# A mixer block on eight cores: one written table of 1821 steps in place of an order merged from weighted lists

### What is the reference?

```python
def reference(x, norm_in_g, w_in, pool_w, ..., w_out, norm_out_g):   # x (4, 4096, 1024) float32
    u = rms_norm(h, norm_in_g[l])
    proj = jnp.einsum('bsd,de->bse', u, w_in[l])                     # 1024 -> 4096
    pool_x, pool_z, m_x, m_z = jnp.split(proj, [D_POOL, 2 * D_POOL, 2 * D_POOL + D_MLSTM], axis=-1)
    y_pool = pool_mixer(pool_x, pool_w[l], pool_scale[l]) * jax.nn.silu(pool_z)   # centred means of 2/4/8/16, 4 groups
    y_m = mlstm_branch(m_x, conv_w[l], conv_b[l], w_q[l], w_k[l], w_v[l], w_gates[l],
                       b_gates[l], mh_norm_w[l], skip_w[l]) * jax.nn.silu(m_z)    # conv 5, 4 heads, chunks of 128, both directions
    y = jnp.concatenate([y_pool.astype(h.dtype), y_m.astype(h.dtype)], axis=-1)
    h = h + jnp.einsum('bse,ed->bsd', y, w_out[l])                   # 2048 -> 1024
    return rms_norm(h, norm_out_g)
```

### What was edited?

`order()` returns one written table of the same kinds of steps instead of merging lists. Besides the table: the store of tile 29's scores has a semaphore of its own (`srst29`), so that its store need not be in order with the others; the first part of the projection (`mxh`) waits for the rounded weights it reads; and a tile buffer's release waits also for `mx` of block 0 in block 2. What each step issues is unchanged.

```diff
-def merged(*lists):
-
-    placed = []
-    for n, elements in enumerate(lists):
-        total = sum(w for w, _ in elements) or 1.0
-        at = 0.0
-        for j, (w, steps) in enumerate(elements):
-            placed.append((at / total, n, j, steps))
-            at += w
-    placed.sort(key=lambda p: p[:3])
-    return [s for p in placed for s in p[3]]
-
-
...
-def scan_list(d, T, kv=()):
-
-    upd = T != (31 if d == 0 else 16)
-    out = [(0.6, [("S", 0, T), ("srst", T)])] + list(kv) if d == 0 else []
-
-    def u(h):
-        return [("U", d, T, h), ("X", d, T, h)] if upd else []
-
-    def cb(h):
-        return [("cb", d, T, h)] if upd else []
-
-    def ev(j):
-        return [("hf", T, j)] if d == 0 else [("ho", T, 2 * j), ("ho", T, 2 * j + 1)]
-
-    out.append((0.8, [("B", d, T, 0)]))
-    out.append((1.4, [("dn", d, T, 0)] + u(0)))
-    out.append((1.4, ev(0) + cb(0) + u(1)))
-    out.append((0.8, cb(1) + [("B", d, T, 1)]))
-    out.append((1.4, [("dn", d, T, 1)] + u(2)))
-    out.append((1.4, ev(1) + cb(2) + u(3)))
-    out.append((0.1, cb(3) + ([("hfst", T)] if d == 0 and T < 30 else [])))
-    return out
-
-
-def b_list(b):
-
-    out = [(2.0, [("gate", b), ("gb1", b)]), (3.5, [("gexp", b), ("gln", b)])]
...
-def scan_blocks():
-
-
-    def spread(start, length, elements):
-        total, at, out = sum(w for w, _ in elements), 0.0, []
-        for w, steps in elements:
-            out.append((start + length * at / total, steps))
-            at += w
-        return out
-
-    scan, gates, fill, tiles = [], [], [], []
-    for i in range(4):
-        b = 4 + i
-        gates += spread(i - 0.25, 0.2, [(1.0, [("gate", b), ("gb1", b)]), (1.0, [("gexp", b), ("gln", b)]),
-                                        (1.0, [("gc", b), ("gz", b)]), (1.0, [("gx", b)])])
-        elements = kv_list(4 * b)
-        for T in range(4 * b, 4 * b + 4):
-            elements += scan_list(0, T, kv_list(T + 1) if T % 4 != 3 else ())
-        scan += spread(i, 1.0, elements)
-        if i < 3:
-            fill += spread(i - 0.2, 1.0, a_list(b + 1))
-        if i < 2:
-            tiles += spread(i - 0.2, 0.85, x_list([x for x in range(4 * b + 9, 4 * b + 13) if x < 32]))
-    fill += spread(2.8, 1.1, [(0.0, [("ldu", 14)])] + bulk_list(15)[:4] + bulk_list(14)[:8] + bulk_list(15)[4:])
...
+ORDER = """
+xdma.0 xdma.1 xdma.2 gdiag xstat.0 xdma.3 bdt.0 xdma.4 cd.0 bdt.8 cd.1 grow.0 bdt.16 xstat.1 wmx.0 bdt.1 bdt.9 grow.1 warm.3 bdt.17 xstat.2 bdt.2
+xstat.3 fold.0 bdt.10 uTa.0 wmx.1 bdt.18 xdma.5 xT.0 fold.1 bdt.3 fold.2 xT.1 xdma.6 fold.3 wmx.2 xT.2 xstat.4 fold.4 bdt.11 bdt.19 bdt.4 wca.0 uTa.2
+bdt.12 bdt.20 xT.3 cd.2 warm.4 bdt.5 xdma.7 uTa.4 xdma.8 xT.4 bdt.13 xn.0 bdt.21 mxh.0 bdt.6 xstat.5 xn.1 fold.5 edge.0 xn.2 uTd.1 bdt.14 bdt.22 xn.3
+mxh.1 fold.6 xn.4 wcp.2 wcd.1 uTd.3 mxh.2 mx.0.0 bdt.7 mx.0.1 xstat.6 mxh.3 cd.3 xstat.7 mx.0.2 conv.0.0 conv.0.1 cd.4 bdt.15 mxh.4 xT.5 xn.5 xn.6
+mx.0.3 wmx.3 wcp.3 mxh.5 fold.7 bdt.23 xstat.8 xn.7 uTd.5 foldev cd.5 mx.0.4 mx.0.5 xdma.9 cd.6 cd.7 xT.6 xstat.9 mxh.6 uTa.6 conv.0.2 conv.0.3 xn.8
...
+dn.0.19.0 X.0.19.0 qst.5 mx.6.0 U.0.19.0 cb.0.18.3 vt.20.1 B.0.19.0 hf.19.0 cb.0.19.0 gln.5 mx.6.1 xstat.31 va1.21 q.5.7 U.0.19.1 X.0.19.1 xn.29
+mx.6.2 cb.0.19.1 gz.5 va1.22 gc.5 U.0.19.2 gx.5 va1.23 S.0.20 B.0.19.1 vt.21.0 xtr.29 mx.6.3 cTa.21 edge.7 cT.20 U.0.19.3 hfst.19 dn.0.19.1 X.0.19.2
+cT.21 vt.21.1 hf.19.1 cb.0.19.2 cTd.20 X.0.19.3 cTd.22 X.0.20.0 cT.22 B.0.20.0 dn.0.20.0 hf.20.0 U.0.20.0 conv.6.0 conv.6.1 X.0.20.1 xn.30 wld.out.0
+cb.0.19.3 X.0.20.2 U.0.20.1 vt.22.0 wld.out.1 mx.6.4 U.0.20.2 mx.6.5 U.0.20.3 xn.31 cb.0.20.0 conv.6.2 conv.6.3 X.0.20.3 S.0.21 dn.0.20.1 cb.0.20.1
...
+U.1.27.2 hn.28 cb.1.27.0 hT.28 dn.1.27.1 wo.29.1 ymt.28 X.1.27.2 ho.27.2 ho.27.3 U.1.27.3 band.13.2 ldc.25 ldct.25 rs.26 oo.29.1 ldh.25 cb.1.27.1
+mz.12.0 ldh.24 X.1.27.3 px.24.1 X.1.26.0 dn.1.26.0 ym.27 mz.12.1 osq.29 cb.1.27.2 bn.27 U.1.26.0 ho.26.0 oo.28.0 band.13.3 X.1.26.1 pz.12.0 X.1.26.2
+ldc.24 nm.27 B.1.26.0 cb.1.27.3 oo.28.1 outt.29 U.1.26.1 cb.1.26.0 wo.28.0 hn.27 wo.28.1 osq.28 sct.26 U.1.26.2 ho.26.1 px.23.0 X.1.26.3 dn.1.26.1
...
+oo.18.1 os.16 ymt.16 hT.16 outt.19 oo.17.0 oo.17.1 outt.18 outt.17 oo.16.0 wo.17.0 wo.17.1 wo.16.0 oo.16.1 outth.0 outth.1 wo.16.1
+"""
...
 def order():
-    folds = [[("bdt", 8 * n + cc) for n in range(3)] for cc in range(8)]
-    steps = [("xdma", x) for x in range(3)] + [("wmx", 0), ("xdma", 3), ("xdma", 4)] + [("wmx", j) for j in range(1, 4)]
-    steps += [("gdiag",), ("cd", 0), ("cd", 1), ("xstat", 0), ("grow", 0), ("grow", 1)]
-    steps += [s for f in folds[:5] for s in f] + [("xstat", 1), ("fold", 0)]
-    steps += [("xn", 0), ("xstat", 2), ("xT", 0), ("xn", 1), ("uTa", 0), ("wca", 0), ("fold", 1), ("fold", 2)]
-    steps += [("xT", 1), ("xn", 2), ("xdma", 5), ("uTd", 1), ("xstat", 3), ("xstat", 4)] + [s for f in folds[5:] for s in f] + [("fold", 3)]
-    steps += [("xT", 2), ("xn", 3), ("xdma", 6), ("uTa", 2), ("fold", 4)]
...
-        steps += merged(scan_list(1, T) + ([(6.0, [])] if T <= 17 else []), fa_list(T + 1) if T < 31 else [], fb_list(T + 2) if 16 < T < 30 else [], part)
-
+
+    return [tuple(int(x) if x.lstrip("-").isdigit() else x for x in t.split(".")) for t in ORDER.split()]
 
 
 def mm_drain(st):
@@ -459,6 +239,11 @@
     if u >= 1:
         engine, drain = pe.plan.freed["pd"][u - 1]
         pe.after(engine, *(("Xa",) + drain[1:] if drain[0] == "X" and dc == 0 else drain))
+
+
+def w_mx_rounded(cc):
+
+    return (("act", "wca", 0), ("dve", "wcd", 1), ("pool", "wcp", 2), ("pool", "wcp", 3))[cc // 2]
 
 
 def mm(lane, k, *st):
@@ -686,7 +471,7 @@
             T = a[0]
             if T < 30:
                 sp.after("dve", "SR", 0, T)
-                e.dma_start(out=k.SR_s[T - 16, :, :].rearrange("p (h t) -> p h t", t=128), in_=sr_of(k, T)[:, :, :]).then_inc(s["srst"], 16)
+                e.dma_start(out=k.SR_s[T - 16, :, :].rearrange("p (h t) -> p h t", t=128), in_=sr_of(k, T)[:, :, :]).then_inc(s["srst29" if T == 29 else "srst"], 16)
         elif kind == "vrst":
             T = a[0]
             sp.wait_ge("pool_vr", T - 15)
@@ -741,7 +526,10 @@
             e.dma_start(out=k.VA3[T % 2][:, :, :], in_=k.VAR_s[T - 16, :, :].rearrange("p (h e) -> p h e", e=257)).then_inc(s[f"ldqv{T % 2}"], 16)
             if T == 30:
                 continue
-            sp.wait_ge("srst", 16 * (T - 15))
+            if T == 29:
+                sp.wait_ge("srst29", 16)
+            else:
+                sp.wait_ge("srst", 16 * (T - 15))
             e.dma_start(out=k.ST[T % 2][:, :, :], in_=k.SR_s[T - 16, :, :].rearrange("p (h t) -> p h t", t=128)).then_inc(s[f"ldqv{T % 2}"], 16)
         elif kind == "ldct":
             T = a[0]
@@ -1242,7 +1030,8 @@
             T = a[0]
             act.after("dve", "oo", T, 1)
             if T == 31:
-                act.wait_ge("srst", 224)
+                act.wait_ge("srst", 208)
+                act.wait_ge("srst29", 16)
                 act.after("pe", "B", 1, 30, 1)
             if T < 31:
                 act.after("pool", "os", T + 1)
@@ -1255,7 +1044,7 @@
     b = x // 4
     if b == 2:
         lane.after("pe", "mxh", 7)
-    elif b > 2:
+    if b >= 2:
         lane.after("pe", "mx", b - 2, 7)
     if b >= 5:
         lane.wait_ge(f"utst{b % 2}", {5: 16, 6: 32, 7: 48}[b])
@@ -1544,6 +1333,7 @@
         elif kind == "mxh":
             cc = a[0]
             wait_u(pe, 0)
+            pe.after(*w_mx_rounded(cc))
             if cc >= 2:
                 pe.after("act", "mxh", cc - 2)
             for kc in range(8):
@@ -1553,7 +1343,7 @@
         elif kind == "mx":
             b, cc = a
             wait_u(pe, min(4 * b + 4, 31))
-            pe.after(*(("act", "wca", 0), ("dve", "wcd", 1), ("pool", "wcp", 2), ("pool", "wcp", 3))[cc // 2])
+            pe.after(*w_mx_rounded(cc))
             n = 510 if b == 7 else 512
             ps = mm(pe, k, *st)
             for kc in range(8):
```

More of the change, by code:

```diff
@@ L149, in px_elements @@
[L149 to L163, removed]
@@ L167 @@
[L167 to L192, removed]
@@ L195, in scan_blocks @@
-def scan_blocks():
-    def spread(start, length, elements):
-        total, at, out = sum(w for w, _ in elements), 0.0, []
-        for w, steps in elements:
-            out.append((start + length * at / total, steps))
-            at += w
-        return out
-    scan, gates, fill, tiles = [], [], [], []
-    for i in range(4):
-        b = 4 + i
-        gates += spread(i - 0.25, 0.2, [(1.0, [("gate", b), ("gb1", b)]), (1.0, [("gexp", b), ("gln", b)]),
-                                        (1.0, [("gc", b), ("gz", b)]), (1.0, [("gx", b)])])
-        elements = kv_list(4 * b)
-        for T in range(4 * b, 4 * b + 4):
-            elements += scan_list(0, T, kv_list(T + 1) if T % 4 != 3 else ())
-        scan += spread(i, 1.0, elements)
-        if i < 3:
-            fill += spread(i - 0.2, 1.0, a_list(b + 1))
-        if i < 2:
```

(90 more changed lines are left out.)

124 lines of the change are left out of this document (76 added, 48 removed), and 3 rows, old and new, of the table placed.

### What does the profiler show before the change?

The page is one execution under the profiler, slowest core; times in us unless marked ns, Lnnn a source line. Parts: engine busy times, 40 slices in busy tenths (PEclk is TensorE's granted clock), DMA queues, the critical chain, the costliest instruction groups (busy, mean ns, idle before and its releaser), DMA issues.

```text
span 758.5 us, 17326 instructions; the slowest of 8 cores (751.5 to 758.5 us)
## 1 busy us (share of the span) xinstructions
PE 658.5 (87%) x5588; PEld 418.1 (55%) x5588; DVE 418.3 (55%) x979; ACT 391.4 (52%) x676; POOL 274.3 (36%) x337
## 2 busy tenths in 40 slices
PE   5998878789798689787878879999999999999896
PEld 4554444455464355454557645666666666666452
DVE  5443444233455677666645775565464756566663
ACT  5466474765766676676634334443344433444331
POOL 4553120211207225247044054233344444323581
PEclk9999999999999999999989999999999999999999
DMA  8637595865945734946955763455466644445422
GB/s 256 226 113 153 120 216 87 124 145 90 218 158 152 216 132 111 228 144 114 252 146 125 135 157 85 120 174 147 119 166 128 174 139 139 130 131 147 127 76 84
DMA packets 85896, 111.88 MB, mean 147 GB/s; under 512 B 45408, under 2 KB 58848, under 8 KB 84272
## 3 DMA queue, kind: packets, MB, share of 16 engines
q1 hardware_dynamic: 79840, 100.01, 48.7%
q0 software_dynamic: 5968, 10.76, 10.1%
HBM read 77.02 MB, written 34.62 MB: 147 GB/s over the span
## 4 chain that ended last, share of the span: by engine, by line
PE 61%; POOL 10%; issue 9%; DVE 9%; ACT 6%; DMA 5%; DVEq 1%; SPq 0%; POOLq 0%; ACTq 0%
PE ps_mm L1560 14%; PE ps_mm L1781 12%; PE ps_mm L1738 11%; PE ps_mm L1726 4%; PE ps_mm L1583 4%; DMA SR_s<-sb_sr 4%; POOL sb_tt L1015 3%; POOL sb_ym L1023 3%; PE ps_bb L1677 3%; PE ps_pd L1690 2%; DVE sb_tt L1461 2%; PE ps_bb L1674 2%; DVE sb_cs L1422 1%; PE ps_pd L1645 1%; ACT sb_ct L1104 1%
## 5 line engine op out<-in xcount | busy, mean ns | idle before, releaser
L1560 PE MATMUL ps_mm<-sb_ut,sb_w_mx 128*128 128x512 bf16 (+1 forms) x512 | 123.7, 388 | 11.6 <-ACT sb_ctb L1133 4.0
L1422 DVE SCALAR_TENSOR_TENSOR sb_cs<-sb_cs,sb_gd,ps_pd 128x257 f32<-128x257 f32 x224 | 97.6, 478 | 23.7 <-PE ps_pd L1690 21.6
L1183 ACT ACTIVATE sb_cb<-sb_cs,sb_gd 128x514 bf16<-128x514 f32 x120 | 85.5, 718 | 20.0 <-DVE sb_cs L1422 17.8
L1560 PEld LDWEIGHTS ps_mm<-sb_ut,sb_w_mx 128*128 128x128 bf16 x512 | 48.3, 99 | 66.8 <-issue 20.1
L1122 ACT ACTIVATE sb_mxt<-ps_mm 128x512 bf16<-128x512 f32 (+1 forms) x64 | 37.8, 595 | 68.9 <-PE ps_mm L1560 68.7
L1481 DVE TENSOR_TENSOR sb_oo<-ps_mm,sb_oo 128x512 f32<-128x512 f32 x32 | 22.1, 692 | 88.8 <-PE ps_mm L1781 88.8
L1015 POOL TENSOR_TENSOR sb_tt<-sb_tt,sb_c 128x1024 f32<-128x1024 f32 x12 | 25.6, 2130 | 115.6 <-DVE sb_tt L1461 115.6
L1781 PE MATMUL ps_mm<-sb_w_out,sb_ym 128*128 128x512 bf16 x256 | 60.4, 379 | 4.9 <-POOL sb_ym L1023 4.9
L1726 PE MATMUL ps_mm<-sb_w_px,sb_utp 128*128 128x512 bf16 x240 | 58.4, 387 | 4.9 <-DVE sb_sr L1390 4.9
L1781 PE MATMUL ps_mm<-sb_w_out,sb_ypt 128*128 128x512 bf16 x256 | 60.5, 379 | 0.2 <-ACT sb_spz L1206 0.2
L1198 ACT ACTIVATE sb_px<-ps_mm 128x512 bf16<-128x512 f32 x34 | 20.2, 594 | 78.2 <-PE ps_mm L1726 78.2
(11 more groups left out here) (183 smaller groups left out, 1324.2 us busy)
## 6 DMA issues: line engine op xcount, KB each, us to landing
sb_xt<-xl SPq DMA_DIRECT2D x32, 512.0 KB, 5.5
sb_oo<-xl SPq DMA_DIRECT2D x16, 512.0 KB, 3.4
out<-sb_oo SPq DMA_DIRECT2D x15, 512.0 KB, 2.7
HF_s<-sb_hf SPq DMA_DIRECT2D x14, 512.0 KB, 5.3
sb_hf<-HF_s SPq DMA_DIRECT2D x14, 512.0 KB, 5.9
VAR_s<-sb_var SPq DMA_DIRECT2D x16, 257.0 KB, 3.4
sb_wst<-w_mx SPq DMA_DIRECT2D x4, 1024.0 KB, 16.4
UT_s<-sb_ut SPq DMA_DIRECT2D x8, 512.0 KB, 5.7
```

What stands on the lines that cost most here:

```text
L1183: e.activation(out=k.CB[T % 2][h][:, :, :], in_=k.CS[h][:, :, :], func=AF.Copy, scale=k.GD[:, T - 16, 4 * d + h:4 * d + h + 1]).then_inc(s ...
L1422: e.scalar_tensor_tensor(out=k.CS[h][:, dc, :], in0=k.CS[h][:, dc, :], scalar=scale, in1=k.PD[:, dc, 0:257], op0=ALU.mult, op1=ALU.add).th ...
L1560: op = e.matmul(ps[:, 0:n], lhsT=k.WMX[:, cc // 2, kc, (cc % 2) * 128:(cc % 2 + 1) * 128], rhs=k.UT[b % 2][:, kc, 2:2 + n], start=(kc == 0 ...
```

### What were the times without the change?

| | us |
|---|---|
| measured, median of 3 (lowest, highest) | 767.87 (764.53, 772.04) |
| profiled execution, its own time | 759.6 |
| its span, slowest core (all cores) | 758.5 (751.5 to 758.5) |
| TensorE busy | 658.5 (87%) |
| TensorE weight load busy | 418.1 (55%) |
| VectorE busy | 418.3 (55%) |
| ScalarE busy | 391.4 (52%) |
| GpSimd busy | 274.3 (36%) |

### Did it help?

Faster: a run takes 8.7% less time than it did.

The kernel took 701.62 us (median, 698.58 to 709.88) against 767.01 us: the ratio is 0.913, 95% interval 0.906 to 0.919. One of the four executions (709.88 us) was in the chip's slower state, with a lower granted clock on a part of the cores; ratios here take the other executions alone, so they are not always the quotient of the medians. The profiled execution itself took 698.58 us, its slowest core (7) spans 697.5 us, and the cores span 679.8 to 697.5 us, where before they spanned 751.5 to 758.5 us.

What follows compares the result with a forecast made beforehand. TensorE was taken to bound the kernel, busy 658.5 of 758.5 us. From 767.9 us, 24 us of recovered idle time came off and 5 us of new waits were added: 749 us, range 731 to 771 us.

Steps and rivals of the forecast that it cites:

- term for new waits: Whole kernel: about 5 us of new waits set against the gain, where fixed places fit the real durations badly.
- First wrong term: TensorE's idle time from 60 to 500 us: a third of 73 us recovered, 24 us; the rest behind real chains.
- Second wrong term: TensorE, whole kernel: exactly the same multiplications, busy 658.5 of 758.5 us, so only the roughly 100 us idle can change.
- Third wrong term: Backward half: already full, 2.5 us lost from 500 to 600 us; the table is worth at most about 4 us there.
- The way to the slower side: Scan steps just ahead of their producers: 1.2 us wait in each of 32 tiles, 38 us, near 782 us; slower 0.16.

### Why the prediction had the direction right and the size wrong

The forecast was 749 us (731 to 771 us); measured were 701.6 us, below the range. The direction and the place, TensorE's many short waits ahead of the backward scan, were right. The sum had one large term much too small, two sources of gain that it put at next to nothing or at nothing, and a term for new waits that was too small as well.

**Main cause of the measured outcome.** TensorE no longer stands before work that isn't ready. Over the eight cores its waits fell from 89.3 to 97.5 us to 33.5 to 45.5 us, and their number from about 100 to about 30; its idle time fell from 101.3 to 47.2 us (medians over the cores), 54 us of the 67 us by which the median span fell. It is the order that does this: the old order in the new code, with only the ten large stores moved to the table's places, took 763.0 us, no change against the kernel before. The gain is spread over the program: with the table used only up to the forward scan the kernel took 750.4 us (ratio 0.978), up to the backward scan 722.2 us (0.940), and throughout 701.6 us (0.913). And it needs several queues at once: with the new table but SyncE alone in its old order, the cleanest test of one queue, the kernel took 757.1 us. With VectorE and ScalarE near their old order it took 968.0 us, with TensorE's sequence new and the rest near the old 912.0 us; in these two many steps had to be moved only so that the program could run, so they show that such lists don't fit each other, and not what each queue's order is worth. GpSimd's order alone was not tried.

**First wrong term, the main one: how much of the idle time is real.** I took a third of the 73 us of idle time between 60 and 500 us as recoverable and the rest as real chains through gates, state updates and transposes. On core 1 TensorE's idle time up to the backward scan fell from 75.7 to 29.1 us, so 46.6 us came back where the sum had 24 us (median over the cores: from 76.6 to 32.8 us). The convolution's waits behind a copy of ScalarE went from 11.0 to 0.5 us, the scan's output bank behind VectorE from 6.3 to 0.7 us: these had been order, not chains. Nothing in the profile had shown that the other two thirds were real, and no engine but TensorE was above 66% busy there, which was the row to believe.

**Second wrong term: busy time taken as constant.** The same multiplications were to cost the same 658.5 us. TensorE's busy time fell as well, on core 1 from 658.5 to 639.6 us, on core 7 from 651.2 to 645.5 us, in the median over the cores from 651.1 to 640.2 us. The clock is no common part of it: the mean granted clock of core 1 rose from 0.981 to 0.986, that of core 7 fell from 0.979 to 0.964, and the median over the cores was 0.979 before and 0.974 to 0.975 in the executions after. The rest I can only estimate, from two rows of core 1's timeline after the change, eight multiplications of 512 columns and the one that follows them (start, duration):

```profile
328.63 1.89 PE L1516 MATMUL ps_mm<-sb_w_px,sb_utp 128*128 128x512 bf16 x8 [1.36 <-ACT sb_var L977]
330.36 0.38 PE L1480 MATMUL ps_pd<-sb_vaf,sb_ct 128*128 128x257 bf16 x2
```

The next one starts 1.73 us after the eight began, while their own record lasts 1.89 us: the last 0.16 us is hidden when work follows at once, and counts as busy time of its own when a wait follows. The median core has 97 waits before and 31 after; 66 waits fewer make about 11 us, as much as the busy time fell. No run isolated this part.

**Third wrong term: the backward half as full.** I read one stretch in its middle, 97.5 us busy of 100, and put at most 4 us on the whole half. As medians over the cores the backward scan fell from 322.9 to 314.4 us and the handover in front of it from 10.0 to 2.5 us. On core 1 the idle time sat at the ends: 6.4 us in the scan's first 22.4 us before, 0.2 us after (this piece lay within the 73 us of the first term), and 3.5 us in 30 us near its end, against none in 22 us after. With the backward part left in the old order behind the new one the kernel took 722.2 us in place of 701.6 us, so the part that I priced at 4 us was worth about 20 us. A few of these are a loss where the two orders meet: on core 1 the backward scan took 326.1 us there, against 323.8 us in the kernel before.

**The term for new waits was too small.** The sum had 5 us. Behind evictions into the buffer of weighted values alone the table has 6.8 us in 3 new waits on core 1 and 11.8 us in 2 on core 7, the slowest.

**The way to the slower side that I named did not occur here.** Steps placed ahead of their producers were to cost 38 us. That a bad fit between the queues can cost more than that is shown by the two patched sets of lists, 147 us (TensorE new, the rest near the old) and 121 us (the reverse) against the kernel before. The table does not suffer it; that this is because all queues were laid out together is argued, not shown.

**How the forward scan depends on SyncE.** With the ten large stores of each block put back to their old places in SyncE's queue, and nothing else changed, the forward scan took 190.4 us in place of 165.3 us and the kernel 726.4 us in place of 701.6 us. On core 1 SyncE stood 31.2 us in 3 waits for the queries' evictions in place of 13.2 us in 2, and the small stores behind could not be issued; ScalarE's wait for the values' store rose from 10.1 to 23.8 us, and TensorE's waits behind the buffers of the values and the scores from 6.8 to 22.2 us. The Trainium skill, page "DMA: Bandwidth & Descriptors", section "Anatomy of one DMA — SWDGE (gpsimd) path", says that DMA engines don't wait on semaphores and that any such wait happens on the issuing sequencer before dispatch; the trace agrees, with SyncE's 31.2 us of standing. The lost time is standing in the queue and not traffic: on each core the 16 values' stores were issued 90.5 to 99.5 us in sum after their data were complete, against 49.8 to 54.5 us in the table, while their time from issue to landing summed to 92.1 to 108.1 us against 106.4 to 125.9 us. The order of the small stores by itself mattered little: with their old sequence the kernel took 702.1 us, although VectorE then waited 16.5 us in place of 0.4 us on core 1.

### What carries over to other kernels?

When the bounding engine shows many short waits and no other engine is near full, count more than half of them as order, not a third; here it was six tenths of the idle time ahead of the backward scan (75.7 to 29.1 us on core 1). Then look at the stages' beginnings, ends and handovers, not only at a stretch in the middle. In-order queues are best ordered together: a step that waits (a large store whose data come late) must not stand in front of small ones that free buffers, and a part of a good order taken over alone can give nothing (763.0 us) or, where the other lists are only patched to it, be far worse than the old one (912.0 us). Fewer waits also shorten the busy time that the profile shows for the bounding engine, so price both.
